# Gates and branches kept with tokens on partitions, and only the merged rows turned

**Profile.** How to read it: one execution, slowest core, us unless ns; L and a number is a source line. 1 busy time by engine, 2 the same in 40 slices (tenths; PEclk the granted TensorE clock), 3 DMA queues, 4 the chain that set the end, 5 groups by cost and what they waited for, 6 DMA issues and landing times.

```text
span 251.8 us, 3008 instructions; the slowest of 8 cores (250.3 to 252.4 us)
## 1 busy us (share of the span) xinstructions
PE 232.9 (92%) x1080; PEld 145.0 (58%) x1080; DVE 207.1 (82%) x219; ACT 180.7 (72%) x254; POOL 54.2 (22%) x44
## 2 busy tenths in 40 slices
PE   0699999999999999799999999799999999997793
PEld 0336687776666467466666654366666666685450
DVE  0315888995799999999859948999999999999934
ACT  2304956948969979888487759479999999998200
POOL 0000430002013000000000000210556667777210
PEclk9999999999999999999999999999999999999999
DMA  6999999999999999879999999999999999999401
GB/s 134 277 346 325 329 317 365 334 327 332 347 337 341 334 333 330 307 269 323 298 320 340 350 351 333 349 371 319 341 337 340 338 340 308 333 330 298 145 0 42
DMA packets 12296, 76.76 MB, mean 305 GB/s; under 512 B 1422, under 2 KB 1784, under 8 KB 3834
## 3 DMA queue, kind: packets, MB, share of 16 engines
q1 hardware_dynamic: 11760, 75.44, 89.8%
q10 hardware_dynamic: 522, 1.14, 1.7%
HBM read 76.04 MB, written 0.27 MB: 303 GB/s over the span
## 4 chain that ended last, share of the span: by engine, by line
PE 50%; DVE 41%; DMA 4%; issue 2%; ACT 1%; POOL 1%; SPq 0%; ACTq 0%
DVE stage_lo L989 31%; PE bank L469 12%; PE bank L471 11%; PE bank L470 11%; PE bank L482 4%; DMA stage<-w_q_dram 4%; DVE taps L1269 3%; PE bank L506 3%; PE bank L553 3%; PE bank L694 2%; DVE taps L1272 2%; DVE up_t L1275 2%; PE bank L702 1%; POOL stat L926 1%; PE bank L703 1%
## 5 line engine op out<-in xcount | busy, mean ns | idle before, releaser
L989 DVE TENSOR_TENSOR stage_lo<-stage,w_hi 128x2048 fp32r<-128x2048 f32 (+1 forms) x65 | 146.1, 2276 | 9.5 <-ACT w_hi L724 9.3
L724 ACT ACTIVATE w_hi<-stage 128x2048 fp32r<-128x2048 f32 (+1 forms) x65 | 120.3, 1876 | 7.0 <-DMA stage<-w_mv_dram 3.1
L469 PE MATMUL bank<-w_hi,h_hi 128*66 128x512 f32 (+1 forms) x192 | 76.8, 400 | 1.4 <-DVE h_lo L1017 1.4
L470 PE MATMUL bank<-stage_lo,h_hi 128*66 128x512 f32 (+1 forms) x192 | 75.6, 394 | 0.0
L471 PE MATMUL bank<-w_hi,h_lo 128*66 128x512 f32 (+1 forms) x192 | 75.6, 394 | 0.0
L926 POOL TENSOR_TENSOR stat<-stat,neg_half 128x2 f32<-128x2 f32 (+3 forms) x7 | 11.2, 1599 | 143.1 <-DVE stat L1022 143.1
L469 PEld LDWEIGHTS bank<-w_hi,h_hi 128*66 128x66 f32 (+1 forms) x192 | 26.4, 138 | 18.0 <-DVE h_lo L1017 2.3
L471 PEld LDWEIGHTS bank<-w_hi,h_lo 128*66 128x66 f32 (+1 forms) x192 | 26.2, 137 | 18.2
L470 PEld LDWEIGHTS bank<-stage_lo,h_hi 128*66 128x66 f32 (+1 forms) x192 | 26.3, 137 | 15.3
L952 POOL TENSOR_TENSOR act<-up_t 128x128 f32<-128x128 f32 x11 | 19.0, 1731 | 33.0 <-ACT up_t L896 33.0
L742 ACT ACTIVATE tok<-bank,stat 66x512 f32<-66x512 f32 x14 | 9.6, 686 | 16.0 <-PE bank L482 8.3
(11 more groups left out here) (128 smaller groups left out, 220.6 us busy)
## 6 DMA issues: line engine op xcount, KB each, us to landing
stage<-w_up_dram SPq DMA_DIRECT2D x22, 1024.0 KB, 9.8
stage<-w_gate_dram SPq DMA_DIRECT2D x12, 1024.0 KB, 14.0
stage<-w_down_dram SPq DMA_DIRECT2D x8, 1024.0 KB, 12.3
stage<-w_conv_dram SPq DMA_DIRECT2D x6, 1024.0 KB, 29.1
stage<-w_branch_dram SPq DMA_DIRECT2D x6, 1024.0 KB, 7.3
stage<-w_o_dram SPq DMA_DIRECT2D x4, 1024.0 KB, 8.5
stage<-w_q_dram SPq DMA_DIRECT2D x4, 512.0 KB, 10.7
stage<-w_mk_dram SPq DMA_DIRECT2D x2, 1024.0 KB, 19.6
```

What stands on the lines that cost most here:

```text
L469: nc.tensor.matmul(dst, x_hi, hi, start=first, stop=False)
L470: nc.tensor.matmul(dst, x_hi, lo, start=False, stop=False)
L724: nc.scalar.activation(w_hi[:, s % SPLIT_SLOTS, 0:WIDTH[PIECES[n]]], staged(n), ACT.Copy).then_inc(hi_ready, 1)
L989: nc.vector.tensor_tensor(stage_lo[:, n % STAGE_SLOTS, part], staged(n), w_hi[:, s % SPLIT_SLOTS, part].bitcast(f32), ALU.subtract).then_i ...
```

**Starting point.**

| what | value |
|---|---|
| time, two runs | 254.43 and 266.13 us (median 260.28) |
| the profiled execution's own time | 254.34 us |
| span of that execution, slowest core | 252.4 us (cores 250.3 to 252.4) |
| granted TensorE clock, mean of each core | 0.996 to 1.000 |
| PE busy on the page | 232.9 us (92%) |
| DVE busy | 207.1 us (82%) |
| ACT busy | 180.7 us (72%) |
| q1, the weights' DMA queue | 75.44 MB, 89.8% of 16 engines |
| all DMA | 76.76 MB, mean 305 GB/s |
| chain that ended last | PE 50%, DVE 41%, DMA 4% |
| transposes (L506 PE) | x108, 225 ns each, most of it pipelined |
| `w_hi<-stage` waits for DMA | under 7.0 us in all |

**Computes.**

```python
h = rms_norm(x, norm_mix)
proj = einsum("bsd,de->bse", h, w_in)
b_c, c_c, x_c, q, k, v, mq, g = split(proj)           # g: 3 x 1024 columns
y_conv = einsum("bsc,cd->bsd", b_c * causal_dwconv(c_c * x_c, conv_w), w_br_conv)
y_attn = einsum("bsc,cd->bsd", sliding_window_attention(q, k, v), w_br_attn)
y_mem = einsum("bsc,cd->bsd", memory_attention(mq, mk, mv), w_br_mem)
g_conv, g_attn, g_mem = split(sigmoid(g + b_gate), 3)
merged = g_conv * y_conv + g_attn * y_attn + g_mem * y_mem
x = x + einsum("bsd,de->bse", merged, w_o)
h = rms_norm(x, norm_ffn)
up = causal_dwconv(einsum("bsd,df->bsf", h, w_up), ffn_conv_w) + b
x = x + einsum("bsf,fd->bsd", silu(gt) * val, w_down)  # gt, val: halves of up
```

**Modification.** The six gate chunks and the six branch chunks are no longer copied to `tok` and turned. VectorE multiplies a gate chunk by the tokens' root and adds the bias in one instruction from PSUM; for that the bias is there as 66 equal rows of 3,072 float32 (811 KB a core), which ScalarE's queue loads behind the memory values. ScalarE takes the sigmoid in place, one instruction of 66x512 for a chunk instead of four of 128x66. VectorE's merge works on 66x512. The two halves of `merged` are then turned, the first behind the branch piece (1, 1), the second behind the first `wo` piece, and ScalarE and VectorE take the rounded copy and the rest straight from PSUM.

```diff
@@ -58,7 +58,7 @@
 Y_PARTS = [slice(0, COLS), slice(COLS, COLS + COLS // 2), slice(COLS + COLS // 2, D)]
 
 
-PARAM_WIDTHS = (("gain_mix", KD), ("gain_mem", KD), ("gain_ffn", KD), ("gate_bias", 3 * KD), ("conv_taps", TAPS * CB),
+PARAM_WIDTHS = (("gain_mix", KD), ("gain_mem", KD), ("gain_ffn", KD), ("conv_taps", TAPS * CB),
                 ("q_gain", 1), ("k_gain", 1), ("mq_gain", 1), ("mk_gain", 1), ("ffn_bias", 2 * FB),
                 ("ffn_taps", TAPS * 2 * FB), ("token_exists", 1))
 PARAM_AT, PARAMS = {}, P
...
@@ -146,18 +146,15 @@
     result("mprobT", 0)
     result("mprobT", 1)
     for j in range(1, GATE_CHUNKS):
-        raw("gate", j, parts=(0,))
-        result("gate", j - 1)
-        raw("gate", j, parts=(1,))
+        raw("gate", j)
         if j == 1:
             result("mattn")
-    before = ("gate", GATE_CHUNKS - 1)
     for key in BRANCHES:
         raw("branch", *key, parts=(0,), of=1)
-        result(*before)
-        before = ("branch", *key)
+        if key == (1, 1):
+            result("merged", 0)
     raw("wo", 0, parts=(0,))
-    result(*before)
+    result("merged", 1)
     raw("wo", 1, parts=(0,))
     raw("wo", 0, parts=(1,))
     result("gain", 7)
...
@@ -271,12 +268,15 @@
         probT = cut(2, NKV, GQA * T, back=2 * D)
         squared = cut(COLS, back=2 * D + COLS)
         squares_out, x2_own, y = cut(D, parts=T, back=0), cut(D, parts=OWN), cut(D, parts=OWN)
+        merged, merge_tmp = cut(D, parts=T, back=0), cut(COLS, parts=T)
         with nc.sbuf_tensor("mem_hi", [P, KD, MEM], f32r) as mem_hi, nc.sbuf_tensor("mem_lo", [P, KD, MEM], f32r) as mem_lo:
             pass
-        sig, merged, merge_tmp = sb("sig", [P, 3 * KD, T]), sb("merged", [P, KD, T]), sb("merge_tmp", [P, QB, T])
+        with nc.sbuf_tensor("older_taps", [P, 2, QB, T], f32) as older_taps:
+            pass
         a_hi = [h_hi[:, n * QB:(n + 1) * QB, TC:TC + T] for n in range(2)] + [sb("a_mem_hi", [P, QB, T], f32r)[:, :, :]]
         a_lo = [h_lo[:, n * QB:(n + 1) * QB, TC:TC + T] for n in range(2)] + [sb("a_mem_lo", [P, QB, T], f32r)[:, :, :]]
-        sb("rest_of_mem_hi_lo", [P, 2 * KD * MEM - (4 * KD + 3 * QB) * T])
+        gate_bias = sb("gate_bias", [T, 3 * D])
+        sb("rest_of_mem_hi_lo", [P, 2 * KD * MEM - 2 * QB * T - 3 * D])
 
         attention_width = TK + QB * T + 4 * KV + 2 * COLS + 2 * NH * TK + QB * TC + 2 * QB * T
         with nc.sbuf_tensor("attention", [P, attention_width], f32) as attention:
...
@@ -286,6 +286,7 @@
         kv_tok, mv_t = cut(2, 2 * KV), cut(2, COLS)
         mqT, mkT = cut(MH, T), cut(MH, MEM)
         bias, probs = cut(NH, TK, parts=T, back=attention_width - QB * TC - 2 * QB * T - 2 * NH * TK), cut(NH, TK, parts=T)
+        gates = cut(3 * D, parts=T, back=attention_width - QB * TC - 2 * QB * T - 2 * NH * TK)
         FLIP = (NH - 1) * REL + TK
         rel_flip = cut(NH, REL, parts=T, back=attention_width - QB * TC - 2 * QB * T - NH * TK)
         rel_window = attention[0:T, attention_width - QB * TC - 2 * QB * T - NH * TK:][:, 0:FLIP]
...
@@ -630,9 +632,7 @@
             for kt in range(2):
                 transposes(("mprobT", kt), [mprobs[:, i, kt * P:(kt + 1) * P] for i in range(MH)])
             for j in range(1, GATE_CHUNKS):
-                project(("gate", j), own_hi, own_lo, parts=(0,))
-                turn(("gate", j - 1))
-                project(("gate", j), own_hi, own_lo, parts=(1,))
+                project(("gate", j), own_hi, own_lo)
                 if j == 1:
                     for t in range(2):
                         wait_taken(pe, ("mprobT", t))
...
@@ -645,15 +645,18 @@
                     signal(("mattn",), last)
 
 
-            before = ("gate", GATE_CHUNKS - 1)
+            def turn_merged(half):
+                pe.wait_ge(merged_ready, half + 1)
+                transposes(("merged", half), [merged[:, (half * QB + c) * P:(half * QB + c + 1) * P] for c in range(QB)])
+
             for branch, half in BRANCHES:
                 if branch == 0:
                     pe.wait_ge(conv_split, 1)
                 else:
                     wait_taken(pe, ("attn",) if branch == 1 else ("mattn",))
                 project(("branch", branch, half), a_hi[branch], a_lo[branch], parts=(0,), of=1)
-                turn(before)
-                before = ("branch", branch, half)
+                if (branch, half) == (1, 1):
+                    turn_merged(0)
 
 
             def turn_x2(half):
...
@@ -661,11 +664,11 @@
                 turn_input(7 + half, x2[:, half * COLS:(half + 1) * COLS])
 
 
-            pe.wait_ge(merged_split, 1)
+            wait_taken(pe, ("merged", 0))
             project(("wo", 0), m_hi, m_lo, parts=(0,))
-            turn(before)
+            turn_merged(1)
             project(("wo", 1), m_hi, m_lo, parts=(0,))
-            pe.wait_ge(merged_split, 2)
+            wait_taken(pe, ("merged", 1))
             project(("wo", 0), m_hi, m_lo, parts=(1,))
             project(("wo", 1), m_hi, m_lo, parts=(1,), halfway=lambda: turn_x2(0))
 
...
@@ -807,6 +810,8 @@
             nc.scalar.activation(sink_e, sink_e, ACT.Exp).then_inc(expd, 1)
             for t in range(2):
                 take(("mv", t), mv_t[:, t, :], bank[BANK[("mv", t)]][:, :], one_stat("mem", t))
+
+            act_.dma_start(gate_bias[:, :], gate_bias_in).then_inc(gate_bias_loaded, 16)
             split_to("conv", 0, "piece", 1)
             take_raw(("mq",), x_root)
             take(("mkT", 0), mkT[:, 0:2, :].rearrange("p a c -> p (a c)"), bank[BANK[("mkT", 0)]][:, :], param("mk_gain"))
...
@@ -845,11 +850,9 @@
 
 
             def gate(j):
-                act_.wait_ge(pe_done, DONE[("gate", j)])
-                for c in range(QB):
-                    ins = nc.scalar.activation(sig[:, QB * j + c, :], blocks(("gate", j), T)[:, c, :], ACT.Sigmoid,
-                                               bias=param("gate_bias", QB * j + c))
-                ins.then_inc(taken[BANK[("gate", j)]], 1)
+                wait_taken(act_, ("raw", ("gate", j)))
+                at_j = slice(j * COLS, (j + 1) * COLS)
+                nc.scalar.activation(gates[:, at_j], gates[:, at_j], ACT.Sigmoid).then_inc(gates_ready, 1)
 
             split_to("gate", 2, "piece", 0)
             for j in range(1, GATE_CHUNKS):
...
@@ -863,11 +866,11 @@
 
             for key in BRANCHES:
                 split_past("branch", *key, "piece", 0)
-                take_raw(("branch", *key))
                 if key == BRANCHES[0]:
                     gate(GATE_CHUNKS - 1)
-
-
+            take_hi(("merged", 0), m_hi[:, 0:QB, :])
+            split_past("wo", 0, "piece", 0, lead=3)
+            take_hi(("merged", 1), m_hi[:, QB:2 * QB, :])
             split_past("wo", 1, "piece", 1)
 
             nc.scalar.activation(table_load, table_load, ACT.Silu)
...
@@ -1190,12 +1193,13 @@
             def take_gate(j):
 
                 name = ("raw", ("gate", j))
-                r = RAWS.index(name)
-                dve.wait_ge(pe_done, DONE[RAWS[r - TOK_SLOTS][1]])
                 dve.wait_ge(pe_done, DONE[name])
-                nc.vector.tensor_scalar(tok[0:T, r % TOK_SLOTS, :], bank[BANK[name]][0:T, :], one_stat("x", 0, T), None,
-                                        ALU.mult).then_inc(taken[BANK[name]], 1)
-
+                at_j = slice(j * COLS, (j + 1) * COLS)
+                nc.vector.scalar_tensor_tensor(out=gates[:, at_j], in0=bank[BANK[name]][0:T, :], scalar=one_stat("x", 0, T),
+                                               in1=gate_bias[:, at_j], op0=ALU.mult, op1=ALU.add)\
+                    .then_inc(taken[BANK[name]], 1)
+
+            dve.wait_ge(gate_bias_loaded, 16)
             take_gate(0)
             split_to("gate", 2, "piece", 0)
             for j in range(1, GATE_CHUNKS):
...
@@ -1211,27 +1215,31 @@
 
 
             def merge(branch, half):
-                name = ("branch", branch, half)
-                at_half = slice(half * QB, (half + 1) * QB)
-                gate = sig[:, branch * KD + half * QB:branch * KD + (half + 1) * QB, :]
-                wait_taken(dve, ("gate", 2 * branch + half))
+                name = ("raw", ("branch", branch, half))
+                at_half = slice(half * COLS, (half + 1) * COLS)
+                j = 2 * branch + half
+                dve.wait_ge(gates_ready, j + 1)
                 dve.wait_ge(pe_done, DONE[name])
-                tmp = merge_tmp[:, :, :] if branch else merged[:, at_half, :]
-                nc.vector.tensor_tensor(tmp, blocks(name, T), gate, ALU.mult).then_inc(taken[BANK[name]], 1)
+                tmp = merge_tmp if branch else merged[:, at_half]
+                nc.vector.tensor_tensor(tmp, bank[BANK[name]][0:T, :], gates[:, j * COLS:(j + 1) * COLS], ALU.mult)\
+                    .then_inc(taken[BANK[name]], 1)
                 wait_taken(dve, name)
                 if branch:
-                    then(nc.vector.tensor_tensor(merged[:, at_half, :], merged[:, at_half, :], tmp, ALU.add))
```

(24 more changed lines are left out.)

**Estimate beforehand.** The prediction took TensorE's queue alone to bound the kernel from 103.5 to 153.9 us. Turns save 2.2 us, less 0.5 us for bias rows and weight waits, is 1.7 us off 254.4: 252.7 us, range 250.5 to 256.0 us.

**Effect.** Slower: a run takes 1.4% more time than it did.

The changed kernel is slower. The ratio to the kernel before is 1.0144, with a 95% interval of 1.0106 to 1.0182; the changed kernel took about 258.2 us (257.6 to 259.2), the kernel before 254.4 and 255.0 us. The profiled execution took 258.94 us, with spans of 254.4 to 257.1 us and a mean granted clock of 0.982 to 0.987 on the cores, where the kernel before had 0.996 to 1.000.

What follows compares the result with a forecast made beforehand.

Steps and rivals of the forecast that it cites:

- The turns' saving: On TensorE's queue from 103.5 to 153.9 us: eleven turns go, two come, at 0.25 us each, saving 2.2 us.
- The end of the stage keeps its order: Behind the last branch, merge, turn and two copies, about 3 us, fit under the two first wo pieces, about 5.5 us.
- have room for their part: Branches and wo: VectorE, busy 18.63 of 24 us, can absorb wider merges, some 3 us; ScalarE loses six tok copies.
- The wider merges: VectorE's ten merge multiplies and adds at 66x512: about 0.75 us each against 0.43, some 3 us more in all.
- The bias rows: 2.4 us of transfer: DMA queue: 0.81 MB at 338 GB/s takes 2.4 us; slack of 1.8 us in the gates leaves some 0.6 us.
- The rival: Behind the gates, loads set the pace: turns save nothing, bias rows cost 2.4 us, merges delay splits; about 257.5 us, no separate chance.

**Why the prediction was wrong.**

It foresaw 252.7 us, in a range of 250.5 to 256.0 us; the changed kernel took about 258.2 us, 1.44% more than the kernel before instead of 0.7% less.

The main cause is that the first half of `merged`, which the first `wo` piece needs, now comes by a longer way, and VectorE's part of it stood in its queue behind two weight splits and two merges. TensorE waited 1.6 us for the merge and 3.7 us for the rest of that half, and ran the next piece at 0.43 instead of 0.23 us a matmul, 2.4 us more. These 7.7 us less the 4.0 us that went with the turns are 3.7 us, and the kernel lost 3.8 us (258.2 against 254.4). Two moves mended it: VectorE runs its splits two pieces ahead instead of four there and makes the rest of this half before the next merge, and ScalarE makes the rounded copy before the last `wo` split. With both, TensorE waits for nothing between the branches and the end of `wo`.

Behind it lies a second cost of about the same size as the saving, the transfer of the bias rows. Three measurements show the sizes one after the other, as ratios to the kernel before: 0.9819 with VectorE's and ScalarE's order mended and a sixth of the bias rows loaded (its gates are then not those of the reference), 0.9991 with the same orders and all bias rows, 1.0144 as it was changed. Taken in this sequence, the turns with the mended orders are worth -1.8%, the rest of the bias rows +1.7% and the order +1.5%; in another sequence the shares differ, as the bias rows alone were worth only 0.7 us in the changed kernel. No run gave the kernel before the mended orders with its turns kept.

- **The turns' saving: eleven turns go from the path and two come, at 0.25 us each, 2.2 us.** The mechanism was right, the size too small. Where nothing else stood in the way, with VectorE's order mended and a sixth of the bias rows, TensorE needed 4.0 us less from the last turn of the conv stage to the first turn behind `wo` (60.0 instead of 64.0 us); with ScalarE's order mended too the kernel took 250.1 to 250.8 us. A turn did cost 0.25 us. Missing from the sum is a wait at one of the eleven, the turn of the second gate chunk:

```profile
103.53 0.46 PE L506 MATMUL bank<-params,tok 66*128 66x66 f32 x4 [1.41 <-DVE tok L1196]
```

TensorE had nothing to do for 1.41 us until VectorE had made the `tok` copy for it. The sum counted this turn at 0.25 us and began its path behind the wait, where TensorE alone sets the pace. It was the turn that made TensorE stop and wait for VectorE; without it TensorE went on with the next piece, and was busy for all of the 14 us from 90 to 104 us instead of 12.59. The turn of the first gate chunk, which the sum left out because VectorE set the pace there, came off as well: with it and the wait the sum is 2.2 + 0.25 + 1.4 = 3.9 us.
- **"The end of the stage keeps its order", about 3 us of work within 5.5 us.** This is the step that failed: the prediction said that merge, turn and copies behind the last branch fit under two `wo` pieces. It looked at the second half of `merged` alone. The first half is wanted one piece after its turn, and between them stand a copy in ScalarE's queue and a subtraction in VectorE's, both behind splits that run four pieces ahead, at 2.8 us a piece. Moving that one subtraction ahead of a split and a merge took the wait from 3.7 us to none and the time from 258.2 to 256.2 us; a wait of 2.0 us for the last merge, now under one `wo` piece, came in its place. Making the same operand late in the kernel before, with no other edit, brought that one to 259.6 and 260.5 us.
- **VectorE and ScalarE "have room for their part".** The busy time of 18.63 of 24 us was read as an average of a stage. VectorE was busy from 111 to 144 us in the changed kernel but for 0.3 us; its spare time in the kernel before lay at the two ends of the stage, 3.0 us ahead of 130.3 us and 3.5 us ahead of 150.9 us. The one at the front went to a split: ScalarE had stood 2.9 us there before a `tok` copy that is now gone, and VectorE took its next split at 127.3 instead of 130.3 us, ahead of the first merge at 129.5 us. The one at the back was of no use to the first half. The wider merges, 0.69 us each (the prediction had put 0.75) instead of 0.43, added 2.1 us with the eight operations ahead of the subtraction. With them on as many columns as before (264) the kernel was 1 us faster, no more; the splits then waited for ScalarE's copies, and these for weights.
- **The bias rows: 2.4 us of transfer, of which the slack of the DMA queue in the gates would hide all but 0.6 us.** Wrong by far, though hidden at first. The slack (a DMA share of 0.84) was taken up fully, and the 0.81 MB took 3.1 us of the DMA engines on the slowest core and not 2.4. In the changed kernel loading a sixth of the rows was worth only 0.7 us, since VectorE was later than the weights. With both orders mended it was worth 4.3 us (254.9 against 250.6 us), and with VectorE's alone about 6 us (255.5 against a single run of 249.6 us). The Trainium skill's page "DMA: Bandwidth & Descriptors", in "Issuing engines are not separate DMA queues", says that loads issued from different engines run on the same 16 DMA engines and interleave; the trace agrees, as the gate weights issued by SyncE landed in 16.2 to 19.0 us (medians of the eight cores) instead of 11.1 to 14.0 us once ScalarE had issued the bias rows.
- **The clock.** The prediction had no term for it. In the kernel before the granted clock of the slowest core was 1.00, that is 2.4 GHz, in every stretch from 0 to 240 us. In the changed kernel it was 0.86 from 130 to 154 us: it fell to 1.2 GHz for 12 matmuls after waits of 1.6 and 3.7 us with one piece between them, and for 8 after 1.6 and 2.0 us where the subtraction stood earlier.
- **The rival.** The prediction's way to 257.5 us named the loads as the pace, the bias rows in full and wider merges that hold up the splits. Its time came within 0.7 us of the measured one, by luck: in the changed kernel the loads did not set the pace, since loading only a sixth of the bias rows gained 0.7 us; they do once the order is mended. And TensorE waited for no split between 130 and 154 us, but for the merge and for the rest of the first half, which stood behind splits.

Why 0.68 MB less is worth 4.3 us, where the DMA engines' own time differed by 2.4 us (3.1% of 253.0 us less 2.2% of 248.3 us), is not settled by a run. Part of it is the metric: with all bias rows three cores had spans of 248.5 to 249.3 us and five of 252.0 to 253.0 us, so the slowest core is 4.7 us longer than with a sixth of them, but the mean core only 3.4 us; nothing here tells what decides which cores escape. Part may be how the rows are spread. In the DMA records of the five profiled kernels that load all bias rows, on any core, never more than 11 of their 66 packets are under way at once, while a load of 64 rows in the same queue reaches 16 and more, and the weights 19 or 20. If the rows go over 11 engines, six to each, those engines were held for 6 x 0.78 = 4.7 us on the slowest core, against 6 x 0.10 = 0.6 us with a sixth; the difference of 4.1 us is an estimate from these packet times and near the 4.3 us. The records do not name the engine of a packet, and no run loaded the rows in another shape.

**What to carry to other kernels.**

When a value goes over one more engine, ask at each engine what stands ahead of it in the queue, not how busy the engine is: look-ahead work for pieces that are four away is worth running after a result that the next piece needs. In a kernel whose DMA engines are full, a constant that is loaded in a wider shape is paid for by weights that come later, at once or as soon as nothing else holds TensorE. When one mend brings little, try it together with the next suspect before ruling either out: here loading a sixth of the bias rows was worth 0.7 us alone and 4.3 us behind the other mend. And when a stage is to be shortened, look one instruction ahead of its first wait-free stretch: here the wait of 1.41 us that went with a turn stood just there.

**What the hardware showed that was not expected.**

- The bias rows, 66 rows of 12 KB from ScalarE's queue, took 3.1 us of the 16 DMA engines for 0.81 MB, about 260 GB/s; the weights moved 75.44 MB in 89.8% of 252.4 us, 333 GB/s, in the kernel before. On the slowest core of the changed kernel a packet of 12 KB took 757 ns and one of 8 KB of the weights 386 ns, and never more than 11 of the 66 were under way at once.
- The granted clock fell to 1.2 GHz for 8 matmuls after waits of TensorE of 1.6 and 2.0 us, with two pieces between them, where the subtraction stood earlier, and for 12 after a single wait of 3.6 us in the kernel before with its operand made late.
